# Long convolutions of two channel chunks back to back on TensorE in a hybrid decoder layer

### Which function is being tuned?

```python
def causal_depthwise_conv(x, w):          # out[t] = sum_k w[k] * x[t - K + 1 + k]
    ...
def token_mixer(...):
    p = jnp.einsum("bsd,dc->bsc", x, w_in)
    b_a, c_a, v_a, val_b, gate_b, g_a, g_b = jnp.split(p, splits, axis=-1)
    y_a = b_a * causal_depthwise_conv(c_a * v_a, conv_a_w)          # 3 taps
    y_a = jnp.einsum("bsc,cd->bsd", y_a, w_out_a)
    u = val_b * jax.nn.sigmoid(gate_b)
    u = causal_depthwise_conv(u, conv_b_w) + conv_b_bias            # 31 taps
    u = jax.nn.silu(layernorm(u, ln_b_gamma, ln_b_beta))
    y_b = jnp.einsum("bsc,cd->bsd", u, w_out_b)
    merged = jax.nn.sigmoid(g_a) * y_a + jax.nn.sigmoid(g_b) * y_b
    return jnp.einsum("bsd,de->bse", merged, w_o)

def channel_mixer(x, w_up, w_down):
    h = jnp.square(jax.nn.relu(jnp.einsum("bsd,df->bsf", x, w_up)))
    return jnp.einsum("bsf,fd->bsd", h, w_down)

# reference: x = layernorm(alpha * x + token_mixer(x)); x = layernorm(alpha * x + channel_mixer(x))
```

### What was edited?

In passes 0 to 2 the calls of conv move from three places in s3, two in s1a and three in up to two in s3, one in s1a and one in up, two chunks at each. In passes 3 to 6 they move from eight places to four (s3 j = 0, up f = 0, 10, 20), while late_taps and conv_sums stay where they were, and the load of VectorE's input for chunk n + 2 is now issued at late_taps of chunk n. The order of tile 0, outside these passes, is kept.

```diff
--- before.py
+++ after.py
@@ -129,10 +129,16 @@
         n = 8 * i + j
         if n + NREP < 8 * NPASS:
             do("spread", *divmod(n + NREP, 8))
-        if n + 2 < 8 * NPASS and n + 2 >= 8 * HY:
+        if n + 2 in (8 * HY, 8 * HY + 1):
             do("late_taps_load", *divmod(n + 2, 8))
         if i < HY:
             do("conv_sums", i, j)
+
+    def late_taps(i, j, lo, hi):
+        do("late_taps", i, j, lo, hi)
+        n = 8 * i + j + 2
+        if hi == KD and n < 8 * NPASS:
+            do("late_taps_load", *divmod(n, 8))
 
     def s1a(i, j):
         for w3 in range(3):
@@ -180,14 +186,17 @@
             use_weights()
             do("s3", i, j)
             if i + 1 < HY:
-                if j in (1, 3, 5):
-                    conv(i + 1, j // 2)
+                if j in (1, 5):
+                    conv(i + 1, j // 4 * 2)
+                    conv(i + 1, j // 4 * 2 + 1)
             elif not last:
+                if j == 0:
+                    conv(i + 1, 0)
+                    conv(i + 1, 1)
                 if j in (0, 3):
-                    conv(i + 1, j // 3)
-                    do("late_taps", i + 1, j // 3, 0, 3)
+                    late_taps(i + 1, j // 3, 0, 3)
                 if j in (1, 4):
-                    do("late_taps", i + 1, j // 3, 3, KD)
+                    late_taps(i + 1, j // 3, 3, KD)
                 if j in (2, 5):
                     do("conv_sums", i + 1, j // 3)
             if not last and i > 0:
@@ -219,8 +228,9 @@
                         norm("ln1", i, e_)
                 if j == 6 and i + 2 < NPASS:
                     do("x_load", i + 2)
-                if i + 1 < HY and j in (2, 5):
-                    conv(i + 1, 3 + j // 4)
+                if i + 1 < HY and j == 4:
+                    conv(i + 1, 4)
+                    conv(i + 1, 5)
             flush()
         else:
             for e_ in range(8 - LATE, 8):
@@ -238,14 +248,17 @@
                 do("up_begin", i)
             do("up", i, f)
             if i + 1 < HY:
-                if f in (8, 16, 24):
-                    conv(i + 1, 4 + f // 8)
+                if f == 16:
+                    conv(i + 1, 6)
+                    conv(i + 1, 7)
             elif not last:
                 if f % 5 == 4 and f > 4 or f == 31:
                     do("conv_sums", i + 1, 7 if f == 31 else 1 + f // 5)
+                if f % 10 == 0 and f < 30:
+                    conv(i + 1, 2 + f // 5)
+                    conv(i + 1, 3 + f // 5)
                 if f % 5 == 0 and f < 30:
-                    conv(i + 1, 2 + f // 5)
-                    do("late_taps", i + 1, 2 + f // 5, 0, KD)
+                    late_taps(i + 1, 2 + f // 5, 0, KD)
             if last and f == 5:
                 do("ln2_stats", i - 1)
             if last and f % 3 == 1 and 6 < f < 29:
```

### What did one profiled run look like?

One profiled execution on the slowest core, in us unless ns is written; L12 is line 12 of the kernel. 1 busy time (PEld: TensorE's weight loads), 2 busy tenths in 40 slices (PEclk: granted clock), 3 DMA queues, 4 the chain that ended last, 5 costly groups with the idle time before them and its releaser, 6 DMA issues.

```text
span 2197.5 us, 33837 instructions; the slowest of 8 cores (2182.9 to 2197.5 us)
## 1 busy us (share of the span) xinstructions
PE 2137.8 (97%) x11570; PEld 978.4 (45%) x11570; DVE 1068.7 (49%) x1453; ACT 908.1 (41%) x1442; POOL 645.8 (29%) x542
## 2 busy tenths in 40 slices
PE   6999999999999989999999999999999999999997
PEld 2444444434444434444444444444444444444456
DVE  2111363822356023733568547853686366753604
ACT  1111232454335614464335533563346334652473
POOL 1000040504424043504432234404450444130232
PEclk9999999999999999999999999999999999999999
DMA  9997759899767996667866556565657555545466
GB/s 151 140 148 141 195 148 215 215 202 177 219 216 164 214 224 207 200 188 166 252 214 191 174 193 214 179 186 181 202 172 214 184 178 185 177 149 180 148 217 204
DMA packets 114889, 413.40 MB, mean 188 GB/s; under 512 B 14624, under 2 KB 61984, under 8 KB 74784
## 3 DMA queue, kind: packets, MB, share of 16 engines
q1 hardware_dynamic: 90576, 310.49, 45.5%
q0 software_dynamic: 13776, 81.86, 22.4%
q10 hardware_dynamic: 10368, 18.88, 2.3%
HBM read 432.15 MB, written 58.79 MB: 223 GB/s over the span
## 4 chain that ended last, share of the span: by engine, by line
PE 78%; DMA 12%; DVE 4%; issue 2%; ACT 2%; POOL 1%; SPq 0%; ACTq 0%; DVEq 0%; POOLq 0%
PE ps L542 74%; DMA wbf<-wsl 6%; PE ps L590 4%; DMA wsl<-wblk 3%; DVE sgt L1025 1%; DMA h<-wblk 1%; ACT tA L849 1%; DMA u0d<-cvb 1%; DMA wsl<-wbf 1%; POOL u L1233 0%; POOL u L1230 0%; PE ps L600 0%; SPq L1323 0%; DVE cvb L1012 0%; DVE sgt L1021 0%
## 5 line engine op out<-in xcount | busy, mean ns | idle before, releaser
L542 PE MATMUL ps<-xbf,wsl 128*128 128x512 bf16 x2624 | 585.3, 380 | 5.4 <-DVE apre L1033 3.1
L542 PE MATMUL ps<-bx,wsl 128*128 128x512 bf16 x2560 | 572.5, 380 | 6.2 <-DMA wsl<-wblk 4.4
L542 PE MATMUL ps<-h,wsl 128*128 128x512 bf16 (+1 forms) x2752 | 550.3, 362 | 10.5 <-DMA wsl<-wblk 9.8
L542 PEld LDWEIGHTS ps<-h,wsl 128*128 128x128 bf16 x2752 | 270.5, 98 | 286.6 <-issue 21.0
L542 PEld LDWEIGHTS ps<-xbf,wsl 128*128 128x128 bf16 x2624 | 253.9, 98 | 316.7 <-issue 18.0
L542 PEld LDWEIGHTS ps<-bx,wsl 128*128 128x128 bf16 x2560 | 248.2, 98 | 316.9 <-issue 24.9
L542 PE MATMUL ps<-xbf,h 128*128 128x512 bf16 x1024 | 226.9, 383 | 18.5 <-DMA h<-wblk 18.5
L977 DVE SCALAR_TENSOR_TENSOR u<-un,cwn_s,u 128x512 f32<-128x512 bf16 x224 | 195.9, 874 | 40.3 <-ACT u L747 20.0
L1230 POOL TENSOR_TENSOR u<-u,mu 128x512 f32<-128x512 f32 x64 | 91.0, 1422 | 415.4 <-ACT mu L764 415.2
L849 ACT ACTIVATE tA<-ps 128x512 f32<-128x512 f32 x256 | 151.5, 592 | 119.8 <-PE ps L542 94.5
L1042 DVE TENSOR_TENSOR tA<-ps,tA 128x512 f32<-128x512 f32 x128 | 86.7, 688 | 211.9 <-PE ps L542 178.9
(11 more groups left out here) (101 smaller groups left out, 1661.5 us busy)
## 6 DMA issues: line engine op xcount, KB each, us to landing
wsl<-wbf SPq DMA_DIRECT2D x226, 1024.0 KB, 5.7
wsl<-wblk POOLq DMA_DIRECT2D x38, 1024.0 KB, 15.7
rep<-u0d SPq DMA_DIRECT2D x256, 135.0 KB, 4.0
wbf<-wsl SPq DMA_DIRECT2D x22, 1024.0 KB, 19.4
yblk<-res ACTq DMA_DIRECT2D x56, 256.0 KB, 5.5
xbf<-xblk POOLq DMA_DIRECT2D x13, 1024.0 KB, 12.9
wbf<-wblk POOLq DMA_DIRECT2D x10, 1024.0 KB, 25.0
xft<-xblk POOLq DMA_DIRECT2D x32, 256.0 KB, 7.1
```

What stands on the lines that cost most here:

```text
L542: m = e.matmul(out, lhsT=l, rhs=r, start=start and k == 0, stop=stop and k == len(pairs) - 1)
```

### How long did it take before?

| | us |
|---|---|
| time, median of 3 runs (lowest to highest) | 2197.74 (2194.68 to 2321.7) |
| the profiled execution's own time | 2199.04 |
| its span, slowest core (all cores) | 2197.5 (2182.9 to 2197.5) |
| TensorE busy | 2137.8 (97%) |
| VectorE busy | 1068.7 (49%) |
| ScalarE busy | 908.1 (41%) |
| GpSimd busy | 645.8 (29%) |
| the convolution's matmuls (L590, 1792 of them) busy | 110.1 |

### What happened to the run time?

The kernel needs nearly the same time, 0.29% less.

The changed kernel takes 0.9971 of the time before, 95% interval 0.9964 to 0.9978: medians 2189.95 against 2195.52 us, of 18 runs each. The ratio is taken over 14 runs of each kernel; the other four of each took over 3% longer, those of the changed kernel with the cores of one die at a lower granted clock. Applied to 2195.5 us the ratio is 6.4 us less (4.8 to 7.9).

A forecast was written before the change was run, and what follows sets the result against it. TensorE, busy 97% of the span, was taken to set the end. Of 6.1 us for 28 switches, 2.6 us early might be lost to weight waits, giving 3.5 to 6, likeliest 5 us: 2192.7 us, within 2184 to 2200.

The forecast's parts named there:

- 28 such switches: TensorE, tiles 1 to 7: pairing removes 28 entries and exits of the convolution's matmuls, about 0.22 us each, 6.1 us.
- The sixteen late switches: Pairs of the tiles after tile 3: their switches, of about 0.22 us each, should reach the kernel's end.
- spread buffer: Three spread buffers, the second group's loaded long before under the old order: no new wait for it expected.
- The twelve early ones: Pairs in tiles 1 to 3, 2.6 us: TensorE waited 14.2 us for weights there; earlier arrival may only wait longer.
- The strongest way to the other side: Doubled evictions, squares and sums free banks late; TensorE waits about 0.4 us per pair, 11 us against 6 gained: 2203 us.
- The likeliest time: Whole kernel: 2192.7 us, from a likeliest gain of 5 us within 3.5 to 6 us.

### Why was the prediction right, and where its sum was not?

**The main cause is shown.** The forecast said that one entry into the convolution's matmuls on 32 columns and one exit together cost TensorE about 0.22 us, and that 28 such switches go. In passes 3 to 6 that is what happens: a pass fell from 234.55 to 233.67 us, on every core within 0.1 us, four pairs at 0.22 us. With one full-width step put between the two convolutions of each pair, at the same places, the pass takes 234.55 us again; with each convolution cut in two halves and a step between them it takes 236.32. These late pairs bring 3.5 us of the 6.4; a kernel with them alone measured 4.2 us less (2.0 to 6.4). The Trainium skill says on its page TensorEngine Tiling (Array Packing), under Key Properties, that changing the tiling mode, not just the tile, drains TensorE. The trace agrees in so far as a second group in the same mode cost nothing beyond its rounds of 0.215 us, and the change of mode 0.10 us in and 0.12 us out. Whether that time is a drain or, say, a first load of weights that nothing hides, no run here separates.

**The sixteen late switches should reach the end: right.** From pass 3 on no core of either kernel waits for a transfer, so no pair waits for its spread buffer either. The time from pass 3's start (the layer norm's statistics at 1012.95 us on the slowest core before) to the last statistics of the kernel is the same on all cores within 0.2 us: 1174.1 us before and 1170.6 after.

**The twelve early ones may be lost to waits for weights: partly so, and the sum lacked a term.** The early passes, in which blocks of weights still come from their float32 source, give the other 2.9 us (6.4 less 3.5; by the interval 1.3 to 4.4). Two things were available there. One is the twelve switches, 2.6 us; in the stretches of passes 1 and 2 that hold no wait for weights, four a pass are seen in full: 0.87 us between the changed kernel and the one with a step put between the convolutions of each pair. The other was put at nothing: moving the early convolutions took away two waits of 0.62 us for VectorE's apre, the product whose writing frees a bank for TensorE, 1.2 us. It came from the places and not from the pairing, since it is gone too in that second kernel, whose convolutions stand apart at the new places. It pays all switches and still took 2.9 us less than before (0.9 to 4.8), so the places alone count. How much of the 2.9 us the early switches add is open: with early pairs alone it was 3.7 us (1.3 to 6.1), but the mean span of the eight cores was the same as with the convolutions apart, 2184.9 against 2185.0 us, and such a mean moves by some 1 us without a cause that was found; and 24 more switches in the early passes cost 1.1 us at the end (from 1.3 less to 3.7 more) where 4.3 to 5.3 were reckoned. What is paid or saved there is in part made up before the end. So the price and the late 3.5 us were right by their mechanism; that the whole sum came as near as it did is partly luck, since a gain that it did not name stands where it counted on some of the early switches.

**The strongest way to the other side failed.** It had two chunks' evictions, squares and sums at one place keep banks back, 0.4 us for each pair. In the late passes nothing of it appears: a pass fell by 0.88 us, the full price of four switches. In the early passes the only new wait that fits it is one for VectorE's running sums, 0.8 us on the slowest core and 0.2 on another, while the 1.2 us for apre went. Why the apre wait went was not tried apart. By the program, which uses eight banks in turn, a step takes another bank when the convolutions ahead of it stand elsewhere, and that would do it; this is argued and not shown.

The likeliest time, 2192.7 us, came from 5 us off a median of 2197.74 of three runs; of 18 runs that median was 2195.52, which accounts for 2.2 of the 2.7 us missed.

### What carries over to other kernels?

When TensorE is the limit, read what a change of matmul shape costs from the starts in the timeline, not from busy time, and lay groups of the same shape side by side: where the buffers and banks allow it, that takes no more than moving a call. Count such savings in full only in passes where every core takes the same time; where cores differ by their waits for transfers, test with a larger dose (more switches, not fewer) before believing the sum. And look at what wait stood at the old place: moving work may remove it, whatever it was moved for.

### What did the runs show of the hardware?

The cost of a switch is very even: 0.22 us with 24 matmuls in a group, with twelve, and with a pair of 48. A second group with its own bank and its own spread buffer, right behind the first, costs none. Not expected was how little of the early passes' time adds up: 24 switches that should have cost 4.3 to 5.3 us lengthened the kernel by 1.1 us (from 1.3 less to 3.7 more).
